# Squares from token rows loaded once more, summed by ScalarE, and a new order of the first stage

## The chip, the cores and the metric

The kernel runs on the 8 cores of one Trainium2 chip. Each core computes 128 of the 1024 tokens' output rows, from its own copies of the inputs in HBM, with nothing exchanged between cores. The metric is the device time of the slowest core, in microseconds (us). A program uses five engines: TensorE (PE, matmuls), VectorE (DVE), ScalarE (ACT), GpSimd (POOL) and SyncE (SP), which issues all loads here.

## What is computed

One layer of an encoder, float32 throughout, with 1024 tokens of 1024 numbers:

```python
h = rmsnorm(x, norm_mix_pre)          # x * rsqrt(mean(x*x) + eps) * w
proj = h @ w_in                       # GLA: q, k, v, gate, r; DSA: q, k, v; indexer: q, k, weights
gla_out = gla_mixer(...)              # chunked gated linear attention
score = sum_h w_h * relu(idx_q_h . idx_k)   # indexer; the 256 best keys of each query are kept
dsa_out = softmax over the kept keys, times v
x = x + rmsnorm(concat(gla_out, dsa_out) @ w_out, norm_mix_post)
x = x + rmsnorm(square(relu(rmsnorm(x, norm_ffn_pre) @ w_ff1)) @ w_ff2, norm_ffn_post)
```

The norm before `w_in` is not applied to the tokens. The kernel multiplies raw tokens by the norm's weights, projects them, and scales each projected row by its reciprocal root `rstd` afterwards. So matmuls can start before the mean squares are known, but everything behind them needs `rstd`. The index keys need it for all 1024 tokens; each goes through a layernorm and a rotary turn.

## The kernel before

**Precision.** TensorE takes rounded float32 operands. Each operand is held as a rounded `hi` part (ScalarE copies, helper `high`, L802) and the rest `lo` (VectorE or GpSimd subtract, helper `low`, L1241 and L1096), and a product is three matmuls: hi*hi, hi*lo, lo*hi (`three`, L369 to L371). "Split" below means this pair. Every 1 MiB chunk of weights or tokens (128 rows by 2048 numbers) goes HBM, raw buffer, hi and lo buffer, TensorE. `CHUNKS` is the order in which they are split, `RAW_SLOT` the raw buffer of each; a load waits until the chunk before it in that buffer has been split (helper `load` on SyncE, L307).

**First stage.** SyncE issues, in this order: `w_pre`, U0 (small projection weights), XT0 to XT2 (transposed tokens, two blocks of 128 features each), two tables, XT3, KD (weights of the shared key and value), five small loads (gate bias, index norm weights, two norm vectors), IQ (index query weights), rope table, KG, cap. All go through one queue. ScalarE scales XT chunks into `xt_hi` and squares the raw ones (L816) into eight buffers; VectorE makes `xt_lo` (L1245) and adds the squares in pairs (L1259, L1262); TensorE sums them over features by matmuls with a column of ones (L466) and VectorE forms `mean_sq` from PSUM (L1278). GpSimd raises that to the power -1/2 (L1117), which gives `rstd`. TensorE projects U0 chunk by chunk (L417 to L421), turns the result (L432), and then runs, with other things between, the eight key-value blocks `dsa_keys(7)` to `dsa_keys(0)` (24 matmuls each, 128 by 128 by 256), two-block gate products (`gate_pair`, L459) and the index query projection. VectorE's order there: split U0, XT0 to XT3 with the adds, KD, gate weights, `mean_sq`, `low("IQ")`, then wait for `rstd` and start the index-key chain (L1285 to L1330), with gates (L1310) in between, then the split of the turned queries (L1345) and keys (`ik_lo`, L1349), `low("KG")`, and the scores (L1359, L1364). Index logits (L503, L504) come in two halves of 512 keys, with one key-value block between.

**Search.** VectorE finds each query's 256th best score bit by bit: 32 steps of a count over 1024 scores (L1376) and two tiny operations. TensorE, ScalarE and GpSimd project and weigh the GLA keys and the token sums meanwhile.

**After it.** VectorE resolves ties (a scan, L1389 to L1392), splits the attention query (`q_lo`, L1394), scales the GLA sums, splits the keys and builds the mask. TensorE projects GR1, then waits for `q_lo`, since GV0 (L391) takes the query's bank, turns the keys, projects GV1 and computes four heads' logits (from L369 on `key`, `q`). VectorE masks each head (L1411) and, when ScalarE has exponentiated it (L963), multiplies by the reciprocal sum (`normalise`, L1418). TensorE turns the probabilities (L664), computes the GLA output (L676, L680), then the attention output, the output projection (`mix`) and the feed-forward network in 8 groups, whose 32 chunks of weights stream through ten raw buffers. GpSimd splits WO0, WO1 and WO2 (L1096) behind each other, then does three steps of the output gate, `v_lo` (L1206), the causal mask (L1209) and the roots of the GLA norm.

Of the kernel before, what the change touches and what calls it, by code (L numbers as in the profile page):

```python
# [18 lines left out]
F32 = mybir.dt.float32  # L19
# [45 lines left out]
CHUNKS = ["U0", "XT0", "XT1", "XT2", "XT3", "KD", "IQ", "KG", "XN0", "DQ0", "XN1", "DQ1", "GQ", "XN2", "XN3",  # L65
# [7 lines left out]
CHUNKS += [f"{k}_{g}{ab}" for k, g in FF_ORDER for ab in "ab"]  # L73
INDEX = {n: i for i, n in enumerate(CHUNKS)}
# [20 lines left out]
RAW_X, RAW_GATE, RAW_OWN, RAW_AT = 6, 7, 8, 9  # L95
FF_RAW_SLOTS = (0, 1, 4, 3, 2, 5)
RAW_SLOT = {"XT3": RAW_X, "XN3": RAW_GATE}
for _i, _n in enumerate(n for n in CHUNKS[:FF_FIRST] if n not in ("XT3", "XN3")):
    RAW_SLOT[_n] = _i % RAW_SLOTS
# [3 lines left out]
for _n in CHUNKS:  # L103
# [13 lines left out]
def block_program(nc, t_in, out):  # L117
    base = ExitStack()
    with base:
# [3 lines left out]
        def region(name, words, *groups):  # L123
# [83 lines left out]
        (sq_d, iq_s, own_gla) = region("own_hold", S, [("sq_d", [P, S])], [("iq_s", [P, HALF], F32R)], [("own_gla", [P, 4, 256])])  # L207
# [5 lines left out]
        half_neg = sb("half_neg", [P, NB])  # L213
        mean_sq = sb("mean_sq", [P, NB])
# [16 lines left out]
        squares = [sq[:, k, :] for k in range(4)] + [sq_b[:, 0, :], sq_b[:, 1, :], sq_c[:], sq_d[:]]  # L231
# [7 lines left out]
            raw_in0 raw_in1 raw_in2 raw_in3 raw_in4 raw_in5 raw_in6 raw_in7 raw_in8 raw_in9 w_hi low_v low_g dq_half wo_used f1_half f2_half squared squared_act sums_used  # L239
# [56 lines left out]
        def _(sp):  # L296
            def free(n):

                sp.wait_ge(*low_done(n))
                if n.startswith("XT"):  # L300
                    sp.wait_ge(q["squared_act"], 2 * int(n[2]) + 2)

            def load(n):
# [10 lines left out]
            load("XT3")  # L314
            load("KD")
# [7 lines left out]
            free("XT3")  # L323
# [42 lines left out]
        def _(pe):  # L366
# [1232 lines left out]
```

## Time and profile before

| | us |
|---|---|
| median of 3 runs (lowest, highest) | 295.29 (295.0, 295.77) |
| the profiled execution | 294.99 |
| its span, first to last instruction of the slowest core (core 4) | 293.1 |
| spans of all eight cores | 289.1 to 293.1 |
| PE busy, of the span | 263.6 (90%) |
| DVE busy | 227.7 (78%) |
| ACT busy | 176.8 (60%) |
| POOL busy | 107.4 (37%) |
| chain that ended last | PE 52%, DVE 32%, ACT 7%, DMA 3% |

The profile is that of one execution. Times in it count from the core's first instruction. Busy shares are averages over stages with different limits, so each stage is read by its own rows. A row of the timeline gives start, duration, engine, line, operation, what is written and read, and in brackets how long the engine had been idle and what ended that. "Granted clock" 1.00 is TensorE's upper level of 2.4 GHz, 0.50 the lower of 1.2 GHz. DMA share is the mean busy share of the core's 16 DMA engines.

### The profile page before, as it was taken

The page shows a single profiled execution, that of the slowest core. Times are in us where ns is not written, and L with a number is a line of the kernel's source. Part 1 is how long each engine was busy: PE and PEld are TensorE (multiplying, and loading weights), DVE is VectorE, ACT ScalarE, POOL GpSimd, SP SyncE. Part 2 cuts the span into 40 slices and gives each one's busy share as a digit, 9 for nine tenths or more (in the row PEclk, how much of TensorE's full clock was granted, in tenths as well). Part 3 has the DMA queues.
Part 4 walks back from the last instruction along what each step waited for, and adds up shares of the span by engine and source line. Part 5 has one row for each costly group of instructions (what it writes and reads, how often), then busy time and mean ns, then how long its engine had stood idle before and what let it go on. Part 6 is the DMA issues. An engine that isn't in the chain of part 4 may idle for free.

```text
span 293.1 us, 3770 instructions; the slowest of 8 cores (289.1 to 293.1 us)
## 1 busy us (share of the span) xinstructions
PE 263.6 (90%) x1452; PEld 224.3 (77%) x1452; DVE 227.7 (78%) x299; ACT 176.8 (60%) x220; POOL 107.4 (37%) x79
## 2 busy tenths in 40 slices
PE   0396799999999989999999599999999999999991
PEld 0274699999899979976478487888888888888870
DVE  0499769568999999999779664995799797887742
ACT  3698504667754624115676836784988878768810
POOL 0000054342978999699999610025000000000001
PEclk9999569999999999999999979999999999999998
DMA  6996991003065324769748683484599999999201
GB/s 143 316 339 106 330 343 66 2 0 146 0 236 195 144 86 177 234 242 309 247 157 296 228 252 145 170 261 184 169 348 314 324 321 351 344 341 345 114 0 73
DMA packets 10218, 61.54 MB, mean 210 GB/s; under 512 B 1636, under 2 KB 2008, under 8 KB 3416
## 3 DMA queue, kind: packets, MB, share of 16 engines
q1 hardware_dynamic: 10200, 61.30, 63.0%
q8 instruction: 11, 0.18, 0.2%
q14 instruction: 7, 0.06, 0.1%
HBM read 60.77 MB, written 0.52 MB: 209 GB/s over the span
## 4 chain that ended last, share of the span: by engine, by line
PE 52%; DVE 32%; ACT 7%; DMA 3%; issue 2%; POOL 2%; DVEq 0%; SPq 0%; POOLq 0%; ACTq 0%
PE ps L369 14%; DVE junk L1376 14%; PE ps L371 14%; PE ps L370 14%; DMA raw<-in_XT 3%; DVE xt_lo L1245 3%; PE ps L391 2%; DVE key L1384 2%; DVE reject L1377 2%; DVE prob L1418 2%; ACT xt_hi L805 1%; DVE scores L1364 1%; PE ps L466 1%; PE ps L742 1%; ACT prob L963 1%
## 5 line engine op out<-in xcount | busy, mean ns | idle before, releaser
L802 ACT CAST ring_hi<-raw 128x2048 fp32r<-128x2048 f32 (+1 forms) x32 | 59.5, 1881 | 11.5 <-DMA raw<-in_U 4.3
L1241 DVE TENSOR_TENSOR ring_lo<-raw,ring_hi 128x2048 fp32r<-128x2048 f32 (+1 forms) x23 | 51.1, 2238 | 15.4 <-ACT ring_hi L802 15.2
L369 PE MATMUL ps<-ring_hi,xt_hi 128*128 128x256 f32 (+1 forms) x152 | 45.5, 299 | 1.4 <-POOL ring_lo L1096 1.4
L370 PE MATMUL ps<-ring_lo,xt_hi 128*128 128x256 f32 (+1 forms) x152 | 44.9, 295 | 0.0
L371 PE MATMUL ps<-ring_hi,xt_lo 128*128 128x256 f32 (+1 forms) x152 | 44.8, 295 | 0.0
L1096 POOL TENSOR_TENSOR ring_lo<-raw,ring_hi 128x2048 fp32r<-128x2048 f32 x9 | 42.7, 4762 | 0.5 <-ACT ring_hi L802 0.5
L1217 POOL TENSOR_SCALAR stat<-stat 128x1 f32<-128x1 f32 x3 | 2.4, 806 | 109.0 <-ACT sq_junk L1079 85.9
L1376 DVE TENSOR_SCALAR_CACHE_REDUCE junk<-scores,key 128x1024 bf16<-128x1024 f32 x32 | 40.9, 1279 | 1.1
L1241 DVE TENSOR_TENSOR more_lo<-raw,more_hi 128x2048 fp32r<-128x2048 f32 x12 | 27.2, 2291 | 6.7 <-ACT more_hi L802 6.7
L369 PEld LDWEIGHTS ps<-ring_hi,xt_hi 128*128 128x128 f32 x152 | 30.2, 198 | 2.0 <-POOL ring_lo L1096 1.6
L370 PEld LDWEIGHTS ps<-ring_lo,xt_hi 128*128 128x128 f32 x152 | 30.2, 198 | 0.5
L371 PEld LDWEIGHTS ps<-ring_hi,xt_lo 128*128 128x128 f32 x152 | 30.2, 198 | 0.4
L802 ACT CAST more_hi<-raw 128x2048 fp32r<-128x2048 f32 x12 | 22.6, 1908 | 3.3 <-DMA raw<-in_F_5b 2.4
L420 PE MATMUL ps<-xt_hi,ring_hi 128*116 128x512 f32 x16 | 7.6, 476 | 12.3 <-ACT xt_hi L805 12.3
L1117 POOL TENSOR_TENSOR rstd<-mean_sq,half_neg 128x8 f32<-128x8 f32 x1 | 3.7, 3687 | 36.8 <-DVE mean_sq L1278 36.8
L369 PE MATMUL ps<-ring_hi,x1t_hi 128*128 128x512 f32 x40 | 16.1, 401 | 0.0
L369 PE MATMUL ps<-ak_hi,ring_hi 128*128 128x256 f32 x56 | 16.0, 285 | 0.0
L370 PE MATMUL ps<-ak_lo,ring_hi 128*128 128x256 f32 x56 | 15.8, 283 | 0.0
L371 PE MATMUL ps<-ak_hi,ring_lo 128*128 128x256 f32 x56 | 15.8, 283 | 0.0
L369 PE MATMUL ps<-ring_hi,ht_hi 128*128 128x512 f32 x40 | 15.7, 392 | 0.0
L371 PE MATMUL ps<-ring_hi,x1t_lo 128*128 128x512 f32 x40 | 15.6, 391 | 0.0
L371 PE MATMUL ps<-ring_hi,ht_lo 128*128 128x512 f32 x40 | 15.6, 390 | 0.0
(272 smaller groups left out, 665.9 us busy)
## 6 DMA issues: line engine op xcount, KB each, us to landing
raw<-in_WO SPq DMA_DIRECT2D x4, 1024.0 KB, 6.4
raw<-in_XT SPq DMA_DIRECT2D x3, 1024.0 KB, 8.3
raw<-in_XN SPq DMA_DIRECT2D x3, 1024.0 KB, 5.8
raw<-in_DQ SPq DMA_DIRECT2D x2, 1024.0 KB, 6.8
w_gr<-in_GR SPq DMA_DIRECT2D x2, 1024.0 KB, 8.6
w_gv<-in_GV SPq DMA_DIRECT2D x2, 1024.0 KB, 8.5
raw<-in_F_0a SPq DMA_DIRECT2D x2, 1024.0 KB, 11.3
raw<-in_F_0b SPq DMA_DIRECT2D x2, 1024.0 KB, 6.9
```

Of the source, the lines that this page charges most:

```text
L369: pe.matmul(out_ap, a_hi, b_hi, start=first, stop=False, skip_group_check=shared)
L370: pe.matmul(out_ap, a_hi, b_lo, start=False, stop=False, skip_group_check=shared)
L371: return pe.matmul(out_ap, a_lo, b_hi, start=False, stop=last, skip_group_check=shared)
L391: m = pe.matmul(ps[:, bank, :], own_t[:, k, :], w[:, i, :], start=(k == 0), stop=(k == KT - 1))
L420: pe.matmul(ps[0:U0_N, hh, :], u_hi[:, k, :], xt_hi[:, k, cols], start=(k == 0), stop=False)
L802: act.copy(split_of(n)[0], raw_of(n)).then_inc(q["w_hi"], 1)
L1096: pool.tensor_tensor(lo, raw_of(n), hi.bitcast(F32), ALU.subtract).then_inc(q["low_g"], 1)
L1241: dve.tensor_tensor(lo, raw_of(n), hi.bitcast(F32), ALU.subtract).then_inc(q["low_v"], 1)
L1245: return dve.scalar_tensor_tensor(out=dst, in0=src, scalar=scale, in1=hi.bitcast(F32), op0=ALU.mult, op1=ALU.subtract)
L1376: link(dve.tensor_scalar(junk[:], scores[:], thr, None, ALU.is_ge, ALU.add, accum_out=count[:]))
L1377: link(dve.tensor_scalar(reject[:], count[:], float(TOPK), bit, ALU.is_lt, ALU.mult))
L1384: lambda: dve.tensor_scalar(key[:], key[:], reject[:], following, ALU.bitwise_xor, ALU.bitwise_xor))
```

## The change

- **Squares.** The tokens are loaded once more as rows (SQ0 to SQ3, 1 MiB each, two blocks of 128 tokens in each; three of them are the chunks XN0 to XN2 read ahead of their own turn). ScalarE squares a row and sums it in the same pass (`accum_out`), straight into `row_mean`. The eight square buffers, VectorE's seven adds, and the sixteen sum matmuls go.
- **Order of loads.** U0 and the first half of XT0 go ahead of `w_pre`; KD follows XT0; then XT1 to XT3, SQ0, the two tables, SQ1 to SQ3, and only then the five small loads, IQ, rope, KG and cap. XT1, XT2, XT3, SQ0 and SQ1 have raw buffers of their own, in regions that are written later.
- **TensorE.** Blocks 7 to 4 of the key-value projection are computed two feature blocks at a time between the small projections (`late_keys`). Blocks 3 and 2 stand behind the IQ projection and before the index transposes, block 1 before the index logits, block 0 between their halves.
- **VectorE.** `low("KD")` moves behind XT0, `low("KG")` ahead of `ik_lo`, and `q_lo` ahead of the scan.
- **ScalarE.** `high("KD")` moves behind XT0; the four late key-value blocks are evacuated together; `v_hi` moves ahead of the first exponential.
- **GpSimd.** `low("WO2")` and the last step of the output gate move behind the causal mask.

```diff
-CHUNKS = ["U0", "XT0", "XT1", "XT2", "XT3", "KD", "IQ", "KG", "XN0", "DQ0", "XN1", "DQ1", "GQ", "XN2", "XN3",
+CHUNKS = ["U0", "XT0", "KD", "XT1", "XT2", "XT3", "IQ", "KG", "XN0", "DQ0", "XN1", "DQ1", "GQ", "XN2", "XN3",
+SQUARE_BLOCKS = {"SQ0": (6, 5), "SQ1": (4, 3), "SQ2": (2, 1), "SQ3": (0, OWN)}
...
 # SyncE
+            load("U0")
+            sp.dma_start(raw_of("XT0")[:, 0:S], t_in["XT0"][:, 0:S]).then_inc(q["first_in"], 16)
             sp.dma_start(w_pre[:], t_in["w_pre"]).then_inc(q["pre_in"], 16)
-            for n in CHUNKS[:4]:
+            sp.dma_start(raw_of("XT0")[:, S:2 * S], t_in["XT0"][:, S:2 * S]).then_inc(q[f"raw_in{RAW_SLOT['XT0']}"], 16)
+            for n in ("KD", "XT1", "XT2", "XT3", "SQ0"):
                 load(n)
             sp.dma_start(tab[:], t_in["tab"]).then_inc(q["tab_in"], 16)
             sp.dma_start(gate_w2[:], t_in["gate_w2"]).then_inc(q["gate_w_in"], 16)
-            load("XT3")
-            load("KD")
+            for n in ("SQ1", "SQ2", "SQ3"):
+                load(n)
...
 # TensorE
+            small_projection(0)
+            late_keys(0)
+            small_projection(1)
+            small_projection(2)
+            late_keys(1)
+            small_projection(3).then_inc(q["u0_ready"], 1)
+            late_keys(2)
...
-            pe.wait_ge(q["squared"], 1)
-            for p in range(NB):
-                m = pe.matmul(ps[:, 2, p:p + 1], squares[0][:, p * P:(p + 1) * P], T["ones"][:, 0:1],
-                              start=(p == 0), stop=(p == NB - 1), skip_group_check=True)
-            m.then_inc(q["sums_used"], 1)
-            dsa_keys(7)
             pe.wait_ge(q["gate_w_split"], 1)
             pe.wait_ge(q["u0_lo"], 2)
             gate_pair(0)
             gate_pair(1)
+            late_keys(3)
             pe.wait_ge(q["mean_ready"], 1)
             gate_pair(2)
-            dsa_keys(6)
             full_projection("IQ", 3, q["iq_ready"])
-            dsa_keys(5)
-            dsa_keys(4)
+            pe.wait_ge(q["z_ready"], 4)
+            dsa_keys(3)
             pe.wait_ge(q["iq_nat"], 1)
             gate_pair(3)
+            dsa_keys(2)
...
 # ScalarE
-                for i in range(2):
-                    act.activation(squares[2 * j + i], raw_of(n)[:, i * S:(i + 1) * S], ACT.Square).then_inc(q["squared_act"], 1)
+            def square_rows(n):
+                act.wait_ge(*raw_landed(n))
+                for i, p in enumerate(SQUARE_BLOCKS[n]):
+                    row = raw_of(n)[:, i * S:(i + 1) * S]
+                    act.activation(row, row, ACT.Square, accum_out=row_mean[:, p:p + 1]).then_inc(q["squared_rows"], 1)
...
 # VectorE
-            dve.wait_ge(q["sums_used"], 1)
-            dve.tensor_scalar(mean_sq[:], ps[:, 2, 0:NB], 1.0 / D, EPS, ALU.mult, ALU.add).then_inc(q["mean_ready"], 1)
+            dve.wait_ge(q["squared_rows"], NB)
+            dve.tensor_scalar(mean_sq[:], row_mean[:], 1.0 / D, EPS, ALU.mult, ALU.add).then_inc(q["mean_ready"], 1)
             low("IQ")
             dve.wait_ge(q["rstd_ready"], 1)
...
 # GpSimd
-            for n in ("WO0", "WO1", "WO2"):
-                low(n)
+            low("WO0")
+            low("WO1")
...
             pool.affine_select(out=attn_m[:], in_=attn_m[:], compare_op=ALU.is_ge, fill=0.0, base=0,
                                pattern=[[0, 4], [1, P]], channel_multiplier=-1).then_inc(q["attn_masked"], 1)
+            pool.wait_ge(q["silu_exp"], 1)
+            pool.tensor_tensor(r_val[:], r_val[:], r_neg[:], ALU.mult).then_inc(q["silu_done"], 1)
+            low("WO2")
             pool.wait_ge(q["o_sq"], 1)
```

## Rows read from the trace of the kernel before

**Rows 1.** Spans of the cores, with the mean granted clock.

```profile
core 1: 292.9 us, clock 0.974
...
core 4: 293.1 us, clock 0.968
```

**Rows 2.** Timeline of VectorE, core 4: start us, us, operation, idle before.

```profile
41.43 0.76 DVE L1285 TENSOR_TENSOR ik_c<-ps,rstd 128x256 f32<-128x256 f32 x2 [1.55 <-POOL rstd L1117]
...
46.12 1.66 DVE L1310 SCALAR_TENSOR_TENSOR gate<-ps,rstd,gate_b_sb 128x256 f32<-128x256 f32 x4
...
56.24 0.69 DVE L1345 TENSOR_TENSOR iq_s<-ps,iq_s 64x512 fp32r<-64x512 f32 x1 [0.23 <-ACT iq_s L879]
...
59.50 1.29 DVE L1349 TENSOR_TENSOR ik_lo<-ps,ik_hi 128x512 fp32r<-128x512 f32 x2 [2.56 <-ACT ik_hi L882]
...
69.24 0.49 DVE L1359 TENSOR_SCALAR scores<-relu_s,iw 128x512 f32<-128x512 f32 x1 [0.45 <-ACT relu_s L892]
...
75.85 1.28 DVE L1376 TENSOR_SCALAR_CACHE_REDUCE junk<-scores,key 128x1024 bf16<-128x1024 f32 x1
```

**Rows 3.** TensorE in windows, core 4: length, busy us (matmuls), clock, DMA share, GB/s.

```profile
12.00:18.00 6.00, 5.67 (x14) 1.00 0.99 321
...
37.40:42.30 4.90, 4.90 (x24) 0.50 0.96 362
...
43.30:48.80 5.50, 5.50 (x48) 1.00 0.31 122
```

**Rows 4.** Timeline of TensorE, core 4.

```profile
54.94 0.38 PE L486 MATMUL ps<-tab,iq_d 128*128 128x128 f32 x2
...
61.98 0.40 PE L503 MATMUL ps<-ik_hi,iq_s 128*128 128x512 f32 x1
...
66.71 0.40 PE L503 MATMUL ps<-ik_hi,iq_s 128*128 128x512 f32 x1
...
139.93 0.70 PE L391 MATMUL ps<-w_gv,own_t 128*128 128x512 f32 x1 [0.86 <-DVE q_lo L1394]
...
154.71 0.58 PE L369 MATMUL ps<-key_hi,q_hi 128*128 128x512 f32 x1
...
167.69 0.38 PE L676 MATMUL ps<-v_own,attn_m 128*128 128x128 f32 x1 [2.30 <-POOL attn_m L1209]
```

**Rows 5.** Timeline of VectorE after the search, core 4: normalisations of heads 0 and 3.

```profile
153.13 5.21 DVE L1418 TENSOR_SCALAR prob<-prob,p_inv 128x1024 f32<-128x1024 f32 x1
...
162.82 0.76 DVE L1418 TENSOR_SCALAR prob<-prob,p_inv 128x1024 f32<-128x1024 f32 x1
```

**Rows 6.** Timeline of GpSimd, core 4.

```profile
37.71 3.69 POOL L1117 TENSOR_TENSOR rstd<-mean_sq,half_neg 128x8 f32<-128x8 f32 x1 [36.82 <-DVE mean_sq L1278]
...
49.75 0.47 POOL L1102 TENSOR_TENSOR iq_r<-iq_n,rope_tab 128x128 f32<-128x128 f32 x1 [2.12 <-ACT iq_n L805]
...
143.17 14.61 POOL L1096 TENSOR_TENSOR ring_lo<-raw,ring_hi 128x2048 fp32r<-128x2048 f32 x3
...
164.66 2.37 POOL L1206 TENSOR_TENSOR v_lo<-kv_n,v_hi 128x1024 fp32r<-128x1024 f32 x1
```

**Rows 7.** Issue of IQ, KB and us to landing: cores 1, 2, 3.

```profile
raw<-in_IQ SPq DMA_DIRECT2D x1, 1024.0 KB, 17.9
...
raw<-in_IQ SPq DMA_DIRECT2D x1, 1024.0 KB, 17.2
...
raw<-in_IQ SPq DMA_DIRECT2D x1, 1024.0 KB, 12.3
```

**Rows 8.** All engines in windows, columns as in 3: core 1, then core 4.

```profile
26.00:28.00 2.00, 0.69 (x4) 0.21 (x2) 2.00 (x2) 2.00 (x3) 0.00 (x0) 1.00 0.18 48
...
263.00:273.00 10.00, 10.00 (x48) 8.28 (x47) 7.60 (x4) 7.71 (x7) 0.00 (x0) 1.00 1.00 351
```

**Rows 9.** Timeline of VectorE, core 1.

```profile
38.51 2.29 DVE L1241 TENSOR_TENSOR ring_lo<-raw,ring_hi 128x2048 fp32r<-128x2048 f32 x1 [1.43 <-ACT ring_hi L802]
...
75.38 1.28 DVE L1376 TENSOR_SCALAR_CACHE_REDUCE junk<-scores,key 128x1024 bf16<-128x1024 f32 x1
```

More of the change, by code:

```diff
@@ L73 @@
 CHUNKS += [f"{k}_{g}{ab}" for k, g in FF_ORDER for ab in "ab"]
+SQUARE_ROWS = ["SQ0", "SQ1", "SQ2", "SQ3"]
+SQUARE_BLOCKS = {"SQ0": (6, 5), "SQ1": (4, 3), "SQ2": (2, 1), "SQ3": (0, OWN)}
+LOADS = CHUNKS[:CHUNKS.index("IQ")] + SQUARE_ROWS + CHUNKS[CHUNKS.index("IQ"):]
 INDEX = {n: i for i, n in enumerate(CHUNKS)}
@@ L93 @@
     LOW_ON[_n] = "V"
-RAW_X, RAW_GATE, RAW_OWN, RAW_AT = 6, 7, 8, 9
+RAW_X, RAW_GATE, RAW_OWN, RAW_AT, RAW_U, RAW_S0, RAW_S1, RAW_KV = 6, 7, 8, 9, 10, 11, 12, 13
 FF_RAW_SLOTS = (0, 1, 4, 3, 2, 5)
-RAW_SLOT = {"XT3": RAW_X, "XN3": RAW_GATE}
-for _i, _n in enumerate(n for n in CHUNKS[:FF_FIRST] if n not in ("XT3", "XN3")):
+RAW_SLOT = {"XT1": RAW_U, "XT2": RAW_X, "XT3": RAW_S0, "SQ0": RAW_S1, "SQ1": RAW_KV, "XN3": RAW_GATE}
+for _i, _n in enumerate(n for n in LOADS[:LOADS.index("F1_0a")] if n not in ("XT1", "XT2", "XT3", "SQ0", "SQ1", "XN3")):
     RAW_SLOT[_n] = _i % RAW_SLOTS
@@ L102 @@
 RAW_BEFORE, RAW_COUNT, _last = {}, {}, {}
-for _n in CHUNKS:
+for _n in LOADS:
     RAW_BEFORE[_n] = _last.get(RAW_SLOT[_n])
@@ L171, in block_program @@
             [("relu_h", [P, 2, HALF]), ("x1", [P, D])])
-        (u0_t, u0_s, ik_lo, ik_hi, junk, ties, run, _, key_lo, r_log, r_neg, sq_junk) = region(
+        (raw_u, u0_t, u0_s, ik_lo, ik_hi, junk, ties, run, _, key_lo, r_log, r_neg, sq_junk) = region(
             "u0_hold", 2 * S,
+            [("raw_u", [P, CHUNK_ELEMS])],
             [("u0_t", [P, S]), ("u0_s", [P, S], F32R)],
@@ L422, in small_projection, with late_keys @@
                 return m
-            for j in range(4):
-                m = small_projection(j)
-            m.then_inc(q["u0_ready"], 1)
+            def late_keys(j):
+                if j == 0:
+                    pe.wait_ge(*low_done("KD"))
+                w_hi, w_lo = by_k("KD", KT)
+                for p in range(OWN, 3, -1):
+                    bank, side = KD_PLACE[p]
+                    cols = slice(p * P, (p + 1) * P)
+                    for k in (2 * j, 2 * j + 1):
+                        m = three(ps[:, bank, side * 256:side * 256 + 256], xt_hi[:, k, cols], xt_lo[:, k, cols],
+                                  w_hi[:, k, :], w_lo[:, k, :], k == 0 and side == 0, k == KT - 1 and side == 1, True)
+                    if j == 3:
+                        m.then_inc(q["kd_ready"], 1)
+            small_projection(0)
[5 more added lines that the diff above has]
+            late_keys(2)
             pe.wait_ge(q["tab_in"], 16)
@@ L494, in _ @@
                     m.then_inc(q["ik_t_ready"], 1)
-            dsa_keys(2)
+            pe.wait_ge(q["iq_t_lo"], 1)
+            dsa_keys(1)
             def indexer_logits(hh):
@@ L825, in _ @@
                 act.copy(u0_s[0:U0_N, cols], ps[0:U0_N, hh, :]).then_inc(q["u0_hi"], 1)
+            square_rows("SQ2")
+            square_rows("SQ3")
             high("IQ")
@@ L959, in _ @@
             act.activation(r_log[:], r_log[:], ACT.Ln, bias=1.0).then_inc(q["silu_log"], 1)
+            act.wait_ge(q["key_roped"], 2)
+            act.copy(v_hi[:], kv_n[:, :, P:256]).then_inc(q["v_hi_done"], 1)
             def softmax_exp(h):
@@ L978, in _ @@
             softmax_exp(1)
-            act.wait_ge(q["key_roped"], 2)
-            act.copy(v_hi[:], kv_n[:, :, P:256]).then_inc(q["v_hi_done"], 1)
             softmax_exp(2)
@@ L1250, in _ @@
                 n = f"XT{j}"
-                dve.wait_ge(q["w_hi"], INDEX[n] + 1)
                 for i in range(2):
+                    dve.wait_ge(*((q["first_hi"], 1) if j == 0 and i == 0 else (q["w_hi"], INDEX[n] + 1)))
                     k = 2 * j + i
@@ L1567, in token_chunks @@
         c[f"XN{j}"] = np.ascontiguousarray(np.concatenate([blocks[p] for p in (6 - 2 * j, 5 - 2 * j) if p >= 0], 1))
+    c["SQ3"] = np.ascontiguousarray(np.concatenate([blocks[p] for p in SQUARE_BLOCKS["SQ3"]], 1))
     c["x_own"] = np.ascontiguousarray(blocks[OWN])
```

86 lines of the change are left out of this document (41 added, 45 removed).

## The prediction, made before the changed kernel was run

> **What bounds the kernel now.** I read the page's chain first: TensorE holds 52% of it, VectorE 32%, and the costliest VectorE line is the threshold search (L1376). So there are three stages: everything before the search, the search, and what follows. All are judged on the slowest cores [rows 1].
>
> Before the search, VectorE starts the index-key chain at 41.43, has its four first gates by 47.78, then finds TensorE late: `ik_lo` starts at 59.50, the fifth score at 69.24, the search at 75.85 [rows 2]. TensorE sets that pace, with eight key-value blocks of 24 matmuls: 24 in 4.9 us at granted clock 0.50 (the 1.2 GHz level), 48 in 5.5 us at 1.00 (2.4 GHz) [rows 3]. The index logits start at 61.98 and, one block later, at 66.71 [rows 4]. The search does not change. After it, the longest single step is `prob` at 153.13, 5.21 us where the last of its kind takes 0.76 [rows 5], while GpSimd runs its three splits of output weights from 143.17 to 157.78 [rows 6].
>
> The loads have a property that matters more after the change than now. The sixteen engines of one queue work through them in order of issue. Core 1 has IQ 17.9 us after its issue, core 3 already after 12.3 [rows 7]. The difference is in the five small loads ahead of it: in 26:28 core 1 moves 48 GB/s at a share of 0.18, though IQ stands issued [rows 8]. Today it is nearly free. On core 1 `low("IQ")` runs from 38.51 to 40.80 [rows 9]; less ScalarE's copy of some 2 us, IQ landed at 36.5, and on core 3, 5.6 less, at 30.9. The split thus ends about when the reciprocal roots are ready anyway (pow on GpSimd, 37.71 to 41.40 on core 4 [rows 6]).
>
> **Before the search.** Four 1 MiB loads (SQ0 to SQ3) are put ahead of the small loads and IQ: 4.19 MB. At 351 GB/s, the rate of a stretch where loads never stop [rows 8], they take 11.9 us. U0 is now issued before `w_pre`, which gives back some 0.4: net 11.5, with 11 and 12.7 as ends (the latter at 321 GB/s, the rate of a stretch of today's first loads [rows 3]). KD moving ahead of XT1 changes no sum up to IQ, since both are still ahead of it.
>
> Which core counts? Core 1 with 36.5 is the worst; core 2, also of the slow kind, has IQ 17.2 after its issue [rows 7], 0.7 less. I take 35.9, near the second, so IQ lands at 47.4. In VectorE's order `low("IQ")` still stands before the index-key chain, and core 1 shows what follows a landing: 36.5 to 40.80 is 4.3 us (copy, the split's 2.29, hand-offs) [rows 9], of which I take 4.2. So the chain starts at L = 47.4 + 4.2 = 51.6, ten us after today's 41.43. The last squares don't set it: SQ3 lands about 8 us or more before IQ, and two squares plus the 3.69 us pow are 6.5.
>
> What does TensorE save? It does blocks 7 to 4 in its load-time gaps, and the sixteen sum matmuls go; that work was ahead of everything up to 54.7. But it now stands idle until IQ, and it must then do, in this order:
> - IQ projection, 24 matmuls from L, at 1.2 GHz after the idle time: to L + 5.1.
> - the wait for four gates, L + 6.35 (47.78 - 41.43 [rows 2]).
> - blocks 3 and 2, two times 2.95 with the last gate pair 0.4: to L + 12.65. (The query's rotation ends by L + 11.4 and the index-key chain at about the same time; neither is last. The rotation takes GpSimd at most 5.2, from 49.75 to TensorE's 54.94 [rows 4, 6], and starts behind the IQ projection and the root of the index keys, at L + 6.2.)
> - both groups of transposes from there. VectorE then has `iq_t_lo` (done 2.0 after, as today: 54.94 to 56.93 [rows 2, 4]), the moved `low("KG")`, a split like IQ's 2.29, and `ik_lo` 1.29: L + 18.2.
>
> Index logits therefore start at L + 18.2, today 61.98. The second half starts one block, 4.73, later [rows 4]. Today the fifth score has slack against that (69.24 is 2.5 after 66.71 [rows 2, 4]), afterwards none: 1.1 behind the first matmul pair and its relu, that is L + 24.1. From the fifth score to the search 6.61 stay [rows 2]: the search starts at L + 30.7 = 82.3. Core 1 starts it at 75.38 today [rows 9]. Loss 6.9 us. Its ends: 1.5 against today's 75.85 with IQ landing as on core 3 (30.9 + 11.5), and 12 with 12.7 us of loads and blocks 3 and 2 at 1.2 GHz, 4.4 more.
>
> The split first load, the private buffers and VectorE's missing adds of squares I cost at nothing: they bring `u0` forward or back by a few us, and the index-key chain waits for IQ's split long after.
>
> **After the search.** `q_lo` moves ahead of the scan and ties. TensorE waits 0.86 for it today, from the end of GR1 to 139.93 [rows 4]; it would be ready some 4 us earlier, so GR1 is last then and 0.86 is all. It carries through GV0, the transposes and GV1 to the first logits.
>
> WO2's split moves behind the attention mask on GpSimd. Two thirds of 14.61 end at 152.9, and the normalisation at 153.13 no longer waits 4.5 us. What is late next is TensorE: logits(2) started at 154.71 [rows 4], now 153.85, half of it ready 1.5 later at 155.4, where VectorE took it at 158.3, behind the 5.21 [rows 5]. Gain at this point 2.8. (`v_hi`, some 1 us on ScalarE, now delays the first exponential; its consumer finishes by 155.0, still under that cover.) Then `v_lo`, 2.37 on GpSimd [rows 6], becomes ready at the moment normalise(1) does, both behind the last mask at some 158.3; today they miss each other. If GpSimd gets in first the three normalisations end at 162.9 (today 163.6 [rows 5]), else at 160.9, and TensorE's state products at 162.1 (0.86 earlier) are last. TensorE turns the probabilities from there, 1.5 us, and no longer waits 2.30 for the mask: the output matmuls that started at 167.69 [rows 4] start at 164.4, gain 3.3 (4.1 without the collision). I take 3.4; ends 0.9 and 5. WO2's split (a third of 14.61) starts some 2 us behind the mask and ends about when the roots behind it on GpSimd are wanted: nothing, and up to 1 us if it is later. The FFN follows, with TensorE busy 10 of 10 us and the DMA share 1.00 [rows 8]; both chains are gated by each other's buffers, so it shifts whole.
>
> The Trainium skill, "SBUF — State Buffer", section on the engine ports, says that VectorE and GpSimd share a port pair as an exclusive lock held for the whole instruction. By that rule `v_lo` blocks normalise(1) and the gain is 3.3; by the row of an undisturbed 0.75 it would be 4.1. The 5.21 us row agrees with the lock.
>
> **The sum.** From search to end core 4 takes 293.1 - 75.85 = 217.3, core 1 292.9 - 75.38 = 217.5 [rows 1, 2, 9]; 217.4 - 3.4 = 214.0. 82.3 + 214.0 = 296.3 us of span. The profiled execution took 1.9 more than its span (294.99 against 293.1) and is 0.3 under the median: 298.5 us.
>
> **Rivals.**
> A. IQ is not that late. The slow 26:28 on core 1 comes while other loads meet; with small loads issued earlier every core might look like core 3: IQ 42.4, L 46.6, search 77.3, end 77.3 + 214.0 + 2.2 = 293.5. For it: 5.6 us of core 1's delay are absent on core 3 [rows 7]. Against: nothing in the change touches the small loads. It decides where every core has IQ before 44: from there on the loss exceeds 3.4. This is the case on the faster side.
> B. TensorE stays at 1.2 GHz through blocks 3 and 2: 4.4 later, 303. For: in 37.4:42.3, behind today's idle stretches, every matmul ran at 0.50 [rows 3]. Against: the same kind of matmuls read 1.00 from 43.3 on.
> C. The end gains nothing beyond `q_lo`, because GpSimd's order moves the collision to another normalisation: 0.9 instead of 3.4, 301.
> D. The early stage costs nothing, as the loads ahead of IQ are faster than any row shows or the index chain's own work hides them, and the end gains 4: 291.
>
> **How the numbers follow.** Forecast (slower, 296.3 to 300.5) 0.48; B or C 0.10, both slower; A 0.24, of which 0.18 faster and 0.06 same; D 0.10, faster; a mixture that ends level 0.08. About 0.3% (0.9 us) is what a measurement tells from no change. Faster 0.28, same 0.14, slower 0.58. The forecast's own range is 296.3 to 300.5; the stated one, 292.5 to 300.8, takes in A and leaves out D and most of B and C.
>
> **What would show it.** Right: IQ landing at 45 to 48 on the slow cores, VectorE idle from about 41 until `low("IQ")`, index-key chain starting 4.2 after the landing, search 5 to 8 us later, and behind it 3.3 us fewer to the end with no 5 us `prob`. Wrong: IQ before 44 on all cores, or a search that starts at 76 or before; then the load sum, not the end, is the step that failed.

## The result, and the profile after

The changed kernel takes 301.47 us (median of four, 299.96 to 301.85; a fifth run took 302.57) against 295.31 for the kernel before: ratio 1.0207, 95% interval 1.0166 to 1.0248. A second set gave 302.17 (ratio 1.0253, 1.0226 to 1.0280). The forecast was 298.5, with 292.5 to 300.8 as its range: the direction came out, the size lies above the range. In some runs of several kernels two or more cores show a lower granted clock and end 11 us or more later; except for the kernel with WO2's split behind the root, times and ratios below are of runs without that.

The profiled execution is the mildest of the first set (299.96, span 298.1). VectorE of its slowest core, core 6 (start, us, operation, idle before), against [rows 2, 9]:

```profile
40.89 0.17 DVE L1303 TENSOR_SCALAR mean_sq<-row_mean 128x8 f32<-128x8 f32 x1 [3.45 <-ACT raw L848]
50.53 2.29 DVE L1274 TENSOR_TENSOR ring_lo<-raw,ring_hi 128x2048 fp32r<-128x2048 f32 x1 [9.46 <-ACT ring_hi L825]
52.85 0.76 DVE L1310 TENSOR_TENSOR ik_c<-ps,rstd 128x256 f32<-128x256 f32 x2
57.55 1.66 DVE L1335 SCALAR_TENSOR_TENSOR gate<-ps,rstd,gate_b_sb 128x256 f32<-128x256 f32 x4
...
67.46 2.29 DVE L1274 TENSOR_TENSOR ring_lo<-raw,ring_hi 128x2048 fp32r<-128x2048 f32 x1
69.78 1.29 DVE L1375 TENSOR_TENSOR ik_lo<-ps,ik_hi 128x512 fp32r<-128x512 f32 x2
...
77.27 0.49 DVE L1384 TENSOR_SCALAR scores<-relu_s,iw 128x512 f32<-128x512 f32 x1 [0.98 <-ACT relu_s L925]
...
83.86 1.28 DVE L1401 TENSOR_SCALAR_CACHE_REDUCE junk<-scores,key 128x1024 bf16<-128x1024 f32 x1
```

The squares are done at 41 (`mean_sq`, at 37.40 on core 4 before), but VectorE then idles 9.46 us for IQ's copy, and the search starts at 83.86 instead of 75.85 [rows 2]. TensorE of the same core, against [rows 4]:

```profile
52.88 0.58 PE L377 MATMUL ps<-ring_hi,xt_hi 128*128 128x256 f32 x1 [10.99 <-DVE ring_lo L1274]
...
65.35 0.60 PE L512 MATMUL ps<-tab,iq_d 128*128 128x128 f32 x4
...
71.13 0.50 PE L528 MATMUL ps<-ik_hi,iq_s 128*128 128x512 f32 x1 [0.51 <-DVE ik_lo L1375]
...
172.14 1.06 PE L699 MATMUL ps<-v_own,attn_m 128*128 128x128 f32 x8
```

What holds both is one landing. ScalarE starts IQ's copy when it has landed:

```profile
48.60 1.90 ACT L825 CAST ring_hi<-raw 128x2048 fp32r<-128x2048 f32 x1 [7.74 <-DMA raw<-in_IQ]
```

Between the last square and IQ stand the five small loads. Windows of all engines on core 6 (length; busy us and count of PE, PEld, VectorE, ScalarE, GpSimd; granted clock; DMA share; GB/s): the sixteen DMA engines are booked (share 0.83 to 1.00) and move a third to two thirds of the rate that they reach from 46 on.

```profile
34.00:36.00 2.00, 2.00 (x16) 1.90 (x15) 0.23 (x1) 1.94 (x5) 0.00 (x0) 1.00 1.00 205
36.00:38.00 2.00, 2.00 (x20) 2.00 (x19) 1.16 (x2) 2.00 (x5) 0.00 (x0) 1.00 0.89 119
38.00:40.00 2.00, 2.00 (x19) 2.00 (x18) 0.00 (x0) 2.00 (x5) 0.00 (x0) 1.00 0.83 221
...
46.00:48.00 2.00, 0.00 (x0) 0.00 (x0) 0.00 (x0) 0.00 (x0) 0.00 (x0) 0.66 1.02 345
```

On core 1 of the same execution they are not booked:

```profile
38.00:40.00 2.00, 2.00 (x19) 2.00 (x18) 0.00 (x0) 2.00 (x5) 0.00 (x0) 1.00 0.18 44
```

So the rate falls in both cases, with engines that are busy in one and mostly idle in the other; why is not shown.

By core, IQ's copy starts at 47.1, 47.1, 46.6, 48.8, 47.2, 47.3, 48.6 and 47.3. On each of the eight cores the index-key chain starts 4.25 us later (that start is L, as in the forecast) and the search at L + 31.0, on core 7 at L + 32.4; from search to end it is 213.9 to 214.5, on core 1 215.3. So the time of a run is read as: the latest of eight landings, fixed distances, and now and then a step.

What follows the search, core 6, VectorE and then GpSimd, against [rows 5, 6]:

```profile
161.36 1.36 DVE L1443 TENSOR_SCALAR prob<-prob,p_inv 128x1024 f32<-128x1024 f32 x1
...
166.95 2.66 DVE L1443 TENSOR_SCALAR prob<-prob,p_inv 128x1024 f32<-128x1024 f32 x1
...
174.87 3.62 DVE L1274 TENSOR_TENSOR ring_lo<-raw,ring_hi 128x2048 fp32r<-128x2048 f32 x1 [0.89 <-ACT ring_hi L825]
```

```profile
166.15 2.90 POOL L1236 TENSOR_TENSOR v_lo<-kv_n,v_hi 128x1024 fp32r<-128x1024 f32 x1 [2.28 <-DVE p_bias L1438]
...
171.75 4.59 POOL L1129 TENSOR_TENSOR ring_lo<-raw,ring_hi 128x2048 fp32r<-128x2048 f32 x1
176.42 2.12 POOL L1245 TENSOR_SCALAR g_ms<-g_ms 128x4 f32<-128x4 f32 x1
```

The 5.21 us normalisation is gone. Instead `v_lo` (166.15 to 169.05) stretches one to 2.66. The forecast had that for normalise(1), but normalise(1) starts 0.06 earlier, at 166.09, and takes 0.75; the stretched one is normalise(2). WO2's moved split (171.75 to 176.34) stretches WO3's on VectorE from 2.29 to 3.62, which the forecast had not, and GpSimd's next step, `g_ms`, takes 2.12 instead of 0.19 and ends with WO3's split. TensorE waits for what stands behind that split, `prob_lo(3)`:

```profile
179.14 0.50 PE L377 MATMUL ps<-prob_hi,v_hi 128*128 128x512 f32 x1 [1.62 <-DVE prob_lo L1456]
```

### The profile page after: what moved, and what is told of

It is laid out like the page before. It is cut to its first block, busy times and chain, and to the rows that moved or that the text cites. A ratio compares the mean times of both kernels' runs of the same rounds, so it can differ in the third digit from the quotient of the medians.

```text
span 298.1 us, 3738 instructions; the slowest of 8 cores (295.9 to 298.1 us)
## 1 busy us (share of the span) xinstructions
PE 259.2 (87%) x1436; PEld 219.2 (74%) x1436; DVE 221.7 (74%) x292; ACT 177.7 (60%) x228; POOL 106.1 (36%) x79
## 4 chain that ended last, share of the span: by engine, by line
PE 53%; POOL 13%; DMA 12%; DVE 10%; ACT 4%; issue 4%; SPq 3%; DVEq 0%; POOLq 0%; ACTq 0%
PE ps L377 15%; PE ps L379 14%; PE ps L378 14%; DMA raw<-in_IQ 8%; POOL ring_lo L1129 7%; PE ps L399 5%; DMA raw<-in_KD 4%; ACT ring_hi L825 2%; SPq L326 2%; DVE ring_lo L1274 2%; PE ps L637 1%; DVE gate L1335 1%; PE ps L765 1%; POOL v_lo L1236 1%; DVE prob L1436 1%
## 5 line engine op out<-in xcount | busy, mean ns | idle before, releaser
L1274 DVE TENSOR_TENSOR ring_lo<-raw,ring_hi 128x2048 fp32r<-128x2048 f32 (+1 forms) x23 | 52.4, 2297 | 25.9 <-ACT ring_hi L825 25.8
L377 PE MATMUL ps<-ring_hi,xt_hi 128*128 128x256 f32 (+1 forms) x152 | 46.1, 304 | 17.7 <-DVE ring_lo L1274 14.1
L378 PE MATMUL ps<-ring_lo,xt_hi 128*128 128x256 f32 (+1 forms) x152 | 45.4, 299 | 0.0
L379 PE MATMUL ps<-ring_hi,xt_lo 128*128 128x256 f32 (+1 forms) x152 | 45.2, 298 | 0.0
L1401 DVE TENSOR_SCALAR_CACHE_REDUCE junk<-scores,key 128x1024 bf16<-128x1024 f32 x32 | 40.9, 1279 | 1.1
L378 PEld LDWEIGHTS ps<-ring_lo,xt_hi 128*128 128x128 f32 x152 | 30.7, 202 | 0.5
L379 PEld LDWEIGHTS ps<-ring_hi,xt_lo 128*128 128x128 f32 x152 | 30.7, 202 | 0.3
L1150 POOL TENSOR_TENSOR rstd<-mean_sq,half_neg 128x8 f32<-128x8 f32 x1 | 1.7, 1655 | 40.3 <-DVE mean_sq L1303 40.3
```

The source lines that it names most:

```text
L377: pe.matmul(out_ap, a_hi, b_hi, start=first, stop=False, skip_group_check=shared)
L378: pe.matmul(out_ap, a_hi, b_lo, start=False, stop=False, skip_group_check=shared)
L379: return pe.matmul(out_ap, a_lo, b_hi, start=False, stop=last, skip_group_check=shared)
L1274: dve.tensor_tensor(lo, raw_of(n), hi.bitcast(F32), ALU.subtract).then_inc(q["low_v"], 1)
L1401: link(dve.tensor_scalar(junk[:], scores[:], thr, None, ALU.is_ge, ALU.add, accum_out=count[:]))
```

## The experiments

**The changed kernel once more**, for a second profile.

> The changed kernel, unedited, for a second profile: the one there is took 299.96, the others 301.2 to 302.6. Theory (a part of the 1.5 us lies in how late IQ lands on the worst core): 300.0 to 302.5, and the slowest core of this profile, if it is above 298.5 of span, has IQ at 49 or later, or TensorE at 0.50 through block 3 or 2. Rival (it lies behind the search): the search starts at 84 or before on every core and more than 214.5 us follow.

Measured: 302.17 us, span 300.5 on core 1. IQ's copy starts there at 49.2 and the search at L + 31.0 = 84.5; 216.0 follow. On the next slowest core, core 4 (299.7), IQ is there at 47.6, the search at L + 32.3, and 215.6 follow. Theory and rival both hold a part: the landing is 1.8 later than the forecast's, and behind the search these two cores need 1.6 to 2.0 more than the 214.0 of most others (core 3 needs 215.2). TensorE of core 1 shows where 1.2 of it come from, the stretch ahead of the output projection (where the other 0.8 of core 1 lie was not found):

```profile
180.50:182.50 2.00, 1.68 (x11) 1.35 (x10) 2.00 (x6) 0.00 (x0) 0.00 (x0) 0.75 1.02 279
182.50:184.50 2.00, 2.00 (x9) 1.60 (x8) 1.37 (x3) 1.07 (x2) 0.00 (x0) 0.50 1.05 340
184.50:186.50 2.00, 2.00 (x9) 1.45 (x8) 0.78 (x2) 0.59 (x1) 0.00 (x0) 0.90 0.92 266
```

TensorE had waited for `prob_lo(3)` (0.69 busy in 178.50:180.50), and the granted clock then reads 0.50, the 1.2 GHz level; core 0 of the same run reads 1.00 throughout and needs 214.0. The 1.3 us in front is the same thing, on core 4:

```profile
56.00:58.00 2.00, 0.21 (x2) 0.00 (x1) 1.97 (x5) 1.75 (x2) 2.00 (x2) 1.00 0.67 279
58.00:60.00 2.00, 1.79 (x8) 1.79 (x9) 1.93 (x4) 1.97 (x3) 1.92 (x4) 0.52 0.02 8
60.00:62.00 2.00, 2.00 (x13) 2.00 (x12) 1.97 (x3) 1.61 (x2) 1.92 (x3) 0.62 0.03 8
```

Behind the wait for four gates (0.21 busy) block 3 runs at half clock: rival B for one block, on some cores. The forecast had no term for either step.

**Which part costs: the end alone, on the kernel before.**

```
VectorE: q_lo ahead of the scan; ScalarE: v_hi ahead of softmax_exp(0)
GpSimd:  low("WO0"), low("WO1") | ... v_lo, attention mask | silu product, low("WO2"), g_ms
```

> The kernel before with only the edits behind the search: q_lo ahead of the scan, v_hi ahead of the first exponential, silu and WO2's split behind the attention mask. Theory (the end gives back what the forecast said): from search to end 3.1 to 3.4 us less, so about 292.0, with no 5 us normalisation; the search starts where it does today (75.4 to 75.9). Then the first stage alone costs 301.5 - 292 = 9.4 us. Rival (the end gains nothing beyond q_lo, 0.9 us): 294.4, and the first stage costs 7.1.

Measured: 292.67 us, ratio 0.9913 (0.9898 to 0.9929). So the end gives 2.5 us, between theory and rival, and the first stage costs 8.8 (301.47 - 292.67) where the forecast had 6.9. That difference takes the end as equal in both; from search to end it takes 214.7 to 215.0 here on all cores, some 0.7 more than in the changed kernel, so the first stage costs rather more than 8.8.

**The small loads behind IQ and the rotation table.**

```
-            (four small loads, w_fpre)
             load("IQ")
             sp.dma_start(rope_tab[:], ...)
+            (four small loads, w_fpre)
             load("KG")
```

> The changed kernel with the five small loads moved behind IQ and the rotation table. Theory (small loads hold IQ up): SQ3 lands at 38 as now, IQ 3 us behind it at 41 to 42 instead of 46.6 to 48.8, the index-key chain starts at 45 to 46, the search at 76 to 78, and the time is 294.5 to 296; the runs lie within 1 us of each other, as the stall that differed from core to core is off the path. Rival 1 (it is the megabytes, not the small loads): IQ still lands at 46 or later, 301. Rival 2 (the stall only moves to gate_b, which the gates wait for): IQ at 42, but the first gates at 52 or later as now they wait for the small loads; 298 to 300.

Measured: 296.52 us, ratio 1.0041 (1.0025 to 1.0056); IQ's copy starts at 39.7 to 42.5, 6.5 earlier on average. The theory holds, with its second rival as a rest: on four cores VectorE waits 1.4 to 2.3 us for the last small load, TensorE falls to 0.50 behind that wait, and the search starts at L + 33.9 to 35.2 there, at L + 31.0 to 32.4 on the others.

**One of the five, 4 KB, taken away from there.**

```
-            sp.dma_start(w_fpre[:], t_in["w_fpre"]).then_inc(q["small_in"], 16)
+            (the same, counted on late_in, ahead of x_own)
```

> The changed kernel with one 4 KB load, w_fpre, moved from ahead of IQ to beside x_own, some 60 us later; the other four small loads stay. Today 2.6 to 6.4 us pass between the landings of gla_w and w_fpre. Theory (this one load holds IQ back): IQ lands at 42.5 to 45, L at 46.5 to 49, the search at 78 to 80.5, and the time is 297 to 298.5. Rival (a landing that late is only how a small load's end shows, the engines worked on IQ meanwhile): IQ at 46.5 to 49 as now, 301.

Measured: 300.15 us, ratio 1.0169 (1.0149 to 1.0190). IQ is there at 44.5 to 47.8, mean 45.7 instead of 47.5. The load costs some 1.8 us, less than the 2.6 to 6.4 between the landings and more than the rival's nothing; neither was right. The figure is a difference of two profiles, and the mean landing of kernels whose loads are the same as here lay between 46.4 and 47.8.

**All five from GpSimd, at its start.**

> The changed kernel with the five small loads issued by GpSimd at its start instead of by SyncE. Theory (their place in the one queue is what costs): they land in the first 20 us and delay the first loads by at most 2 us, IQ lands at 41 to 42.5, gates wait for nothing, search at 77 to 78.5: 295 to 296.5. Rival (small descriptors cost the same engine time wherever they stand): what IQ gains is lost at XT0 and the squares, IQ at 46 or later, 300 or more.

Measured: 301.95 us, ratio 1.0236 (1.0200 to 1.0273). The rival holds: KD's copy starts at 17.4 to 23.8 instead of 11.6 to 14.5, the last squares are done at 44.0 to 50.6 instead of 38.6 to 41.8, and IQ's copy starts at 44.5 to 50.4, on six cores right behind the squares and not at IQ's landing. The small loads take their time from the large ones wherever they are issued.

**Their form: two packed loads at the same place.**

```
-            for dst, name, n in ((gate_b, ...), (ik_w, ...), (ik_b, ...), (gla_w, ...)):
-                sp.dma_start(dst[:], t_in[name].to_broadcast([P, n]))...
-            sp.dma_start(w_fpre[:], t_in["w_fpre"])...
+            sp.dma_start(small_a[:], t_in["small_a"])...   # 128 x 384, rows repeated
+            sp.dma_start(small_b[:], t_in["small_b"])...   # 128 x 136
```

> The changed kernel with the five small loads replaced by two at the same place in the queue, from arrays that hold the rows repeated for all 128 partitions: 1536 and 544 bytes per partition, 260 KB together as before. Theory (it is the form of the loads, short pieces and one row read 128 times, that costs): IQ 1 us for the bytes behind SQ3 plus its own 3, at 41.5 to 43.5, the search at 77 to 78.5 with or without a 1.3 us clock step, 295.5 to 297. Rival (any small load at that place stalls the queue, or the squares' loads still differ from core to core): IQ at 46 or later, 300 or more.

Measured: 295.94 us, ratio 1.0028 (1.0005 to 1.0050). IQ's copy starts at 40.9 to 43.0 on the eight cores. The same 260 KB; 5.8 us of mean landing are the form. (Two things change in it together: fewer and longer pieces, and rows that are read once from their own place instead of one row read 128 times.) Windows of its core 2 over the same stretch:

```profile
36.00:38.00 2.00, 2.00 (x20) 2.00 (x19) 1.23 (x2) 2.00 (x4) 0.00 (x0) 1.00 1.00 324
38.00:40.00 2.00, 2.00 (x19) 1.90 (x17) 0.17 (x1) 2.00 (x5) 0.00 (x0) 1.00 0.97 312
```

324 and 312 GB/s where the changed kernel moves 119 and 221.

**The megabytes alone.** The second half of each row is left out, so four of the eight mean squares are wrong.

```
+                    sp.dma_start(raw_of(n)[:, 0:S], source[:, 0:S])...   # SQ0 to SQ3
```

> The changed kernel with each of the four loads of squares cut to its first 1024 columns (2.1 MB instead of 4.2), ScalarE squaring the same row twice, so the same work with the wrong mean for four of the blocks. It sizes the megabytes alone. Theory (the megabytes set IQ's landing at the rate of a stretch that never stops, 351 GB/s): IQ lands 6.0 us earlier on every core, 40.5 to 44, L follows 4.25 behind the start of its copy, and the time is 296 to 297, or a little above where the reciprocal roots become last. Rival (IQ hangs on the small loads, not on the megabytes): at most 2 us, 300.

Measured: 296.14 us, ratio 1.0038 (1.0012 to 1.0064). On five cores of the profiled run IQ is there at 38.8 to 40.1, more than the forecast 6 us earlier; on the other three at 44.2, 44.3 and 48.0. The difference between core 2 (first line) and core 3 (second) is again in the small loads:

```profile
34.00:36.00 2.00, 1.27 (x12) 1.10 (x12) 1.00 (x2) 2.00 (x5) 0.00 (x0) 1.00 0.13 31
...
34.00:36.00 2.00, 1.41 (x12) 1.26 (x12) 1.15 (x2) 2.00 (x5) 0.00 (x0) 1.00 0.95 349
```

Core 2 moves 31 GB/s at a share of 0.13, as core 1 did in [rows 8]. On three of the five early cores IQ's copy follows the squares directly, so IQ had landed before. So the bytes cost what the sum said or more, and the stall, up to 9 us on one core, comes on top and on a different core from run to run.

**VectorE's order.** low("IQ") behind the first four gates.

> The changed kernel with VectorE's split of IQ moved behind the index-key chain's first half and the first four gates. Theory (the landing of IQ binds through TensorE, not VectorE's order): the key chain starts at 43 instead of 52.9, TensorE's wait for four gates (1.5 us behind the IQ projection) goes, the rest (projection, blocks 3 and 2, transposes) still hangs on IQ at 47 to 49: search 1 to 2 us earlier, 299.5 to 300.5. Rival (VectorE's order is what costs the ten us of idle time): the chain's 9 us come back, search at 76, 293 to 295.

Measured: ratio 1.0104 (1.0068 to 1.0140), 297.8 and 298.9. The key chain starts at 40.6 to 43.2, the search at 78.8 to 82.1. The time is about 3 us less, but not all of that is the edit: counted from the start of IQ's copy the search comes at 33.0 to 35.8, mean 34.3, against 35.3 on most cores of the changed kernel, so the edit is worth some 1.2 us, as the theory had it. IQ itself, whose load is not touched, is there at 46.4 on average instead of 47.5. TensorE's wait for gates is gone, and the key chain no longer runs beside GpSimd's rotation (0.69 us an operation instead of 0.84 to 0.90).

**IQ ahead of the squares**, its load, copy, split and projection.

> The changed kernel with IQ loaded, copied, split and projected ahead of the four loads of squares. Theory (position of IQ behind 4.19 MB and the small loads costs): IQ lands at 27 to 28; now the squares are last, with SQ3 at 41 to 42 and the reciprocal roots at 46 to 48, and the gates wait for the small loads behind SQ3; index transposes at 58 to 60 instead of 65.4, search at 77 to 79: 295 to 297.5. Rival (the roots of the squares or the small loads hold the same chain as long as IQ did): search at 82 or later, 300 to 302.

Measured: 296.17 us, a single run. The roots become last: L at 45.2 to 46.7, search at L + 32.3 on all but one core. The theory is within its range; the 4.2 MB are still ahead of the roots.

**KG's split back to its place, twice.**

> The changed kernel with VectorE's split of KG back behind the index-key split and the logarithm of the gates, where the kernel before has it. Theory (VectorE is last ahead of the index logits, so the moved split's 2.29 us is all on the path): ik_lo and the search 2.3 us earlier, 299.0. Rival (TensorE's block 1, up to 70.6, is last ahead of the logits at 71.1): at most 0.5 us, 301.

> The kernel of kg_back again. Theory (VectorE gains 0.7 us by the order of KG's split, the rest was a draw of IQ's landing): 300.8 to 301.6, mean of the eight spans 296.7. Rival (the 2.3 us repeat, so something ahead of or behind the search gains too): 299.2 to 300.2, mean of the spans 295.5.

Measured: 299.45 (ratio 1.0158, 1.0134 to 1.0182) and 300.52 (1.0178, 1.0139 to 1.0217). The search comes at L + 30.3, 0.7 earlier, on all cores of the first profile and five of the second (31.7 on the others), because TensorE's block 1 is then last, as the rival said. Against the 302.17 of the changed kernel another 1 to 2 us are gone. IQ's landing, which no edit here touches, is 0.8 to 0.9 earlier on average (46.6 and 46.7 against 47.5); whether that is chance, and what the rest is, stays open.

**q_lo alone, on the kernel before.**

> The kernel before with one edit, q_lo ahead of the scan and the ties. Theory (TensorE's 0.86 us wait is all it costs): 0.9 us less, 294.1; with end_only at 292.67 the rest of the end (1.7 us) belongs to WO2's split and its neighbours. Rival (another wait takes its place): 295.0.

Measured: 292.03 us, ratio 0.9901 (0.9881 to 0.9921): 2.9 us, three times the 0.9. The kernel before itself has the explanation: its cores 2 and 7 need 214.6 and 214.7 from search to end, the other six 217.3 to 217.6. The first normalisation and the third of GpSimd's splits, on core 2 and then on core 4:

```profile
151.80 0.75 DVE L1418 TENSOR_SCALAR prob<-prob,p_inv 128x1024 f32<-128x1024 f32 x1
151.88 5.13 POOL L1096 TENSOR_TENSOR ring_lo<-raw,ring_hi 128x2048 fp32r<-128x2048 f32 x1
...
153.13 5.21 DVE L1418 TENSOR_SCALAR prob<-prob,p_inv 128x1024 f32<-128x1024 f32 x1
153.19 4.60 POOL L1096 TENSOR_TENSOR ring_lo<-raw,ring_hi 128x2048 fp32r<-128x2048 f32 x1
```

One of the two delays the other, and on these cores they meet within 0.1 us: the profile puts the normalisation 0.08 ahead on cores 2 and 7, where it takes 0.75, and 0.05 to 0.07 ahead on five others, where it takes 5.2. Differences that small don't say which was served first. Larger ones do: on core 5 the split is 0.62 ahead and the normalisation takes 4.51; in end_qlo the normalisation is some 0.45 ahead on every core and takes 1.04 to 1.06. The Trainium skill, "SBUF — State Buffer", section "SBUF: two separate sides", says that whichever of the two engines starts first gets their shared port pair for the whole instruction. The trace agrees where the starts are 0.45 us or more apart.

The 4.5 us themselves are not what the kernel loses: the last normalisation ends 87.7 us after the search's start on core 2 and on core 4. What comes later is the exponential and, through the gate product and `v_lo` on GpSimd, the causal mask, for which TensorE waits 2.30 us on core 4 [rows 4] and 1.23 on core 2:

```profile
165.09 1.16 PE L676 MATMUL ps<-v_own,attn_m 128*128 128x128 f32 x8 [1.23 <-POOL attn_m L1209]
```

That is 1.3 us, counted from the search (91.8 against 90.6). The rest, 1.6 us, comes behind it, and there core 4's clock has fallen, core 2's has not:

```profile
168.00:170.00 2.00, 2.00 (x15) 2.00 (x14) 2.00 (x1) 0.00 (x0) 0.00 (x0) 0.67 1.04 274
170.00:172.00 2.00, 2.00 (x8) 1.60 (x8) 0.23 (x1) 1.14 (x8) 0.14 (x1) 0.50 0.67 201
```

```profile
165.00:167.00 2.00, 1.91 (x17) 1.91 (x18) 1.11 (x2) 1.39 (x1) 0.04 (x1) 1.00 1.06 385
167.00:169.00 2.00, 2.00 (x14) 1.63 (x13) 1.77 (x2) 1.73 (x9) 0.51 (x2) 1.00 0.88 295
```

All six cores with the longer wait read 0.50 to 0.71 there; the two with the shorter one, and all eight of this run (wait 1.22 or 1.23), read 1.00. Half a microsecond on VectorE thus decided over 1.3 us of waiting and 1.6 us of half clock.

**WO2's split back, in the changed kernel.**

> The changed kernel with WO2's split back behind WO1's on GpSimd; q_lo, v_hi and the silu stay where the change puts them. Theory (q_lo's 0.9 us already moves the first normalisation out of the third split's way, as on the two cores of the kernel before that need 214.6 instead of 217.3 us; the moved WO2 split only collides with WO3's): search to end 213.5 to 214.3, 301 to 302.2, at most 0.7 less than the changed kernel. Rival (the moved split is what removes the 5 us normalisation here): 303.5 or more, search to end 216.5.

Measured: 304.02 us, ratio 1.0293 (1.0241 to 1.0346). The rival holds: with `v_hi` ahead of the first exponential the normalisation starts 77.5 us after the search's start, not 76.8 as in the run before, and the third split starts at 77.0, so here it does fall into it on every core. VectorE and GpSimd of core 3:

```profile
161.93 4.65 DVE L1442 TENSOR_SCALAR prob<-prob,p_inv 128x1024 f32<-128x1024 f32 x1
```

```profile
151.43 14.61 POOL L1129 TENSOR_TENSOR ring_lo<-raw,ring_hi 128x2048 fp32r<-128x2048 f32 x3
```

It ends at 166.58, half a microsecond behind the last split (166.04). From search to end it takes 215.7 to 217.0.

**WO2's split behind the root of the attention output**, on end_only.

> The kernel of end_only with WO2's split behind the reciprocal root of the attention output instead of ahead of it. Theory (the split of WO2 on GpSimd, 4.6 us, and VectorE's of WO3, 3.62 instead of 2.29, slow each other and hold the root): the root is ready some 4 us earlier, WO3's split stands alone for a part, prob_lo(3) comes 0.5 to 1.3 us earlier: 291.5 to 292.2. Rival (TensorE's output matmuls are last there, or mix waits for WO2): 292.7 or more.

Measured: 306.21 us, ratio 1.0367 (1.0345 to 1.0389). Four of the eight cores of the profiled run, all on one die, end at 288.1 to 288.9, below all of end_only's (289.0 to 290.9), with 213.3 to 213.6 from search to end: WO3's split takes 2.29 again, and the collision does go. But the other four read 0.81 of clock through the FFN and take 302.3 to 303.9, and so do some or all cores in each of seven runs. The place of the step was right and the version is useless. Why the clock is held down in nearly every run of this kernel was not found.

**Key-value blocks later**, on end_only.

```
 transposes of iq_d and ik_d together | dsa_keys(3) | logits(0) | dsa_keys(2) | logits(1) | 1, 0
```

> The kernel of end_only with TensorE's key-value blocks 3 and 2 moved: both groups of index transposes stand together, block 3 behind them, block 2 between the two halves of the index logits; ScalarE takes blocks 3 and 2 out of PSUM behind its relus. Theory (TensorE, not VectorE, is last ahead of the logits in the kernel before, where VectorE waits 2.56 us for ik_hi and 1.6 for the first relu): logits 3.1 us earlier, search at 71.5 to 72.5 instead of 74.2 to 75.9, 289 to 290. Rival (what is taken off the front comes back in the search's shadow, as keys and values reach GpSimd later): the search earlier, but TensorE waits behind it: 291.5 to 292.7.

Measured: ratio 0.9924 (0.9899 to 0.9949), 292.8. Search at 69.2 to 71.6, on average 3.9 us earlier than in end_only, then 218.7 to 219.3 to the end, 4 us more. The rival holds. VectorE of core 7 now waits for the query, which GpSimd and TensorE prepare in the search's shadow, and its masking stands behind a split:

```profile
132.67 0.69 DVE L1389 TENSOR_TENSOR q_lo<-ps,q_hi 128x512 fp32r<-128x512 f32 x1 [2.06 <-ACT q_hi L938]
...
144.12 4.81 DVE L1404 TENSOR_TENSOR scores<-scores,cap_sb 128x1024 f32<-128x1024 f32 x1
```

**The version to keep: q_lo ahead and packed small loads, on the kernel before.**

> The kernel of end_qlo (the kernel before with q_lo ahead) with the five small loads packed into two. Theory (IQ lands at 30 to 31 on every core, so the cores where the index-key split or TensorE's projection of IQ came late fall in line): 291.0 to 292.0. Rival (IQ's landing is hidden there on every core): 292.2, as end_qlo.

Measured: 291.48 us, ratio 0.9873 (0.9840 to 0.9906), 3.7 us under the kernel before and 10 under the changed one. Nearly all of it is q_lo's: against end_qlo (292.03) the packed loads give 0.5 us, and the two intervals overlap, so that part is not shown. IQ is there at 31.1 to 33.0 on all eight cores (31.3 to 36.6 before), and 213.8 to 214.1 follow the search.

## Why the forecast was too low, step by step

- **IQ's landing, 47.4: the step that failed.** The bytes were sized well enough, and 47.4 is even the average core (47.5 in both profiles). But the stall was taken from one middling core of one execution (35.9, core 2's kind), and the time goes by the worst. In the kernel before a core's stall was hidden unless IQ landed after some 37 (41.43 - 4.2); once IQ is last on every core, the time is the latest of eight draws: 48.8 in the mild run, 49.2 in the next profile, and no core had the undisturbed 42.4 (earliest 45.4). That the small loads cause it is shown by small_late and small_packed. It is 1.4 to 1.8 of the 3.0 us that are missing. Rival A, IQ before 44, did not come: it takes small_packed or small_late to get there.
- **L = landing + 4.2, logits at L + 18.2, search at L + 30.7: right,** measured 4.25, 18.3 and 31.0. So were the order of who is last (TensorE's blocks to L + 12.5, then VectorE with KG's split) and the clock of the IQ projection (0.50 on core 6). The 2.95 us of a block stand in no row; [rows 3] give 2.75, which changes little.
- **The clock behind the gate wait:** rival B was priced for two blocks at 4.4 us with all cores in it. It comes on single cores, for 1.3 to 1.4 us. The same for 1.2 us behind `prob_lo(3)`; neither was in the sum, and with L to search (0.3) they are the rest of the miss.
- **Behind the search, 217.4 - 3.4 = 214.0: the number came out (213.9 to 214.5 where the clock does not fall), partly by luck.** The output matmuls of the GLA start 88.3 us after the search's start instead of 91.8: 3.5 earlier, the 3.3 to 3.4 of the forecast. Behind them two amounts nearly cancel that were not in the sum: TensorE no longer runs at half clock there, 1.6 us less, and it waits for `prob_lo(3)` and `o_gla`, behind the collision of WO2's split with WO3's, 2.4 us more (both from the stretch up to the output projection: 12.1 us before, 10.6 on core 2 before, 12.9 now). The terms were wrong too. The forecast had the third split start at 152.9, safely ahead of the normalisation; it starts at 153.19, beside it, and so q_lo decides over it. q_lo was put at 0.9 and WO2's split at most of the rest; q_lo alone brings 2.9. What WO2's move removes is a collision that the change's own `v_hi` brings back, and what it adds is the one with WO3's split: together 0.6 us worse than q_lo alone (292.67 against 292.03). The forecast cost WO2's split at "nothing, and up to 1 us".
- **The sum.** For the second profile: landing +1.8, L to search +0.3, search to end +2.0, the rest of the time outside the span 1.8 instead of 2.2: 298.5 + 3.8 is near the 302.3 of that run.

## What to carry to other kernels

Before a load is moved onto the path, look at what stands beside it in the queue on every core, and forecast the latest core of several executions, not one core's row. A short wait ahead of two engines that block each other can be worth several times its length: find which one starts first, and by how much, on every core, before a large operation is moved out of the way, and follow the delay to what TensorE waits for. Pack small per-partition constants into one load where they stand ahead of a load that the kernel waits for. When an edit is judged by one profile, count from an event that the edit doesn't touch: IQ's landing alone differed by up to 1.4 us on average between kernels with the same loads.

## What the runs showed of the hardware

- Five small loads of 260 KB together (1024, 256, 256, 512 and 32 bytes a partition, the first four one row repeated) in front of IQ delay it by some 6 us, and 31 to 221 GB/s are moved meanwhile, at a DMA share between 0.13 and 1.00; as two loads with the rows laid out 5.8 us of that are gone. Issued by GpSimd they cost as much (301.95 us). The Trainium skill, "DMA: Bandwidth & Descriptors", in its rules for kernel authors asks to coalesce many small transfers, and says in "Issuing engines are not separate DMA queues" that all of them run on the same 16 DMA engines; small_packed and small_pool agree.
- How long they stall differs from core to core (sq_half: IQ's copy starts at 38.8 to 48.0 in one execution) and from run to run.
- A TensorE wait of 1 to 2 us within an otherwise busy stretch was followed by the 0.50 clock on some cores and not on others of the same execution, at a price of 1.2 to 1.4 us each time. In the kernel before, a wait of 2.30 us for the mask was followed by it on all six cores that had it (1.6 us), a wait of 1.23 on neither of two.
- A VectorE normalisation (0.75 us alone) and a GpSimd split that meet within 0.1 us of recorded start go either way: 0.75 or 5.2 us.
